# Router on raw rows in column groups, and the first layer norm's scale and shift regrouped

## The edit

The transposes take the raw residual rows, before any normalisation. The router weights are scaled by `ln1_g` and have the mean of each column taken away, so that the rows' own mean drops out; the reciprocal root and the constant from `ln1_b` are applied to the logits afterwards, ahead of one sigmoid for all tiles. The router multiplies 256 tokens at a time, its eight chunks spread over four groups of 32 output partitions (column groups), and a small matmul by `fold` sums the four groups and turns the logits. For all tiles VectorE takes the mean off and multiplies by `ln1_g` in one pass. Tiles 2 and 3 get root and `ln1_b` in one more VectorE pass; tiles 0 and 1 get the root on ScalarE and `ln1_b` by an accumulating transfer from GpSimd's queue. Two blank tiles are written by ScalarE in place of two transfers, the first split of an expert weight (`cast_lo(U_MOE)`) moves behind the lists, and five dummy fp32 matmuls are added. The bank plan, the buffers and the semaphores follow suit and are left out here.

```diff
@@ -553,6 +554,10 @@
 
     @block.sync
     def _(sp):
+        def store_x1(t):
+            sp.wait_ge(x1_ready[t], 1 if t >= 2 else 16)
+            sp.dma_start(x1_dram[tokens_of(t), :], x1[:, t, :]).then_inc(x1_stored, 16)
+
         def load(j, source, n, per=0, i=None):
 
             if RAW <= j < U_MOE:
@@ -568,14 +573,12 @@
                 sp.wait_ge(y_zeroed, 16 * 2 * TT)
             elif j == U_MOE + 3 * MORE:
 
-                sp.wait_ge(unit_used, U_MOE)
-                for q in range(2):
-                    sp.dma_start(xg[:, q, :], y_dram[tokens_of(q), :]).then_inc(xg_blank, 16)
-                sp.wait_ge(*filled(("x1T", TT - 1, 1)))
-                for t in range(TT):
-                    sp.wait_ge(x1_ready[t], 1)
-                    sp.dma_start(x1_dram[tokens_of(t), :], x1[:, t, :]).then_inc(x1_stored, 16)
-            elif j == U_MOE + 3 * MORE + 4:
+                store_x1(0)
+                store_x1(1)
+                sp.wait_ge(weighted, TT)
+                store_x1(2)
+                store_x1(3)
+            elif j == U_MOE + 3 * MORE + 3:
                 sp.wait_ge(gathered[0], 16)
             sp.dma_start(raw_slot(j).rearrange("p (c n) -> p c n", n=n), source).then_inc(
                 raw_there(j)[0], 16)
@@ -900,10 +903,8 @@
         def normalise(t):
 
             act.wait_ge(rstd_ready, 6 + t)
-            for half in range(2):
-                cols = slice(half * 512, (half + 1) * 512)
-                act.activation(x1n[t][:, cols], x1[:, t, cols], ACT.Identity, scale=rstd[:, t:t + 1],
-                               bias=mu_rstd[:, t:t + 1]).then_inc(normalised, 1)
+            act.wait_ge(weighted, t + 1)
+            act.activation(x1[:, t, :], x1[:, t, :], ACT.Copy, scale=rstd[:, t:t + 1]).then_inc(normalised, 1)
 
         def copy_x1T(t):
             for half in range(2):
@@ -912,28 +913,27 @@
                 act.copy(x1T[:, 4 * half:4 * half + 4, tokens_of(t)],
                          bank(name)[:].rearrange("p (c n) -> p c n", c=4)).then_inc(frees(name), 1)
 
-        def score(t):
-
-            if t == 0:
-                act.wait_ge(*drained("router_bias"))
-            act.wait_ge(*filled(("router", t)))
-            act.activation(scoresT[0:EXPERTS, tokens_of(t)], bank(("router", t))[0:EXPERTS, tokens_of(t)],
-                           ACT.Sigmoid, bias=router_col[0:EXPERTS, 0:1]).then_inc(frees(("router", t)), 1)
-
+        def copy_parts(pair):
+
+            cols = slice(256 * pair, 256 * pair + 256)
+            act.wait_ge(*filled(("router", pair)))
+            act.copy(logit_parts[:, cols], bank(("router", pair))[:, cols]).then_inc(frees(("router", pair)), 1)
+
+        copy_x1T(0)
+        copy_x1T(1)
         normalise(0)
         normalise(1)
-        copy_x1T(0)
-        normalise(2)
-        copy_x1T(1)
-        normalise(3)
         copy_x1T(2)
-        score(0)
         copy_x1T(3)
-        score(1)
+        copy_parts(0)
+        copy_parts(1)
+        act.wait_ge(logits_ready, 1)
+        act.activation(r_s[:].rearrange("p t g e -> p (t g e)"), r_sb[:].rearrange("p t g e -> p (t g e)"),
+                       ACT.Sigmoid).then_inc(scored, 1)
         cast_hi(U_MOE)
-        score(2)
-        score(3)
         cast_hi(U_MOE + 1)
+        for q in range(2):
+            act.activation(xg[:, q, :], iota[:, 0:1].to_broadcast([P, D]), ACT.Copy, scale=0.0).then_inc(xg_blank, 1)
         cast_hi(U_MOE + 2)
         cast_hi(U_MOE + 3)
 
@@ -1425,12 +1425,14 @@
             dve.bn_stats(stats[:, t, n, :], half).then_inc(dve_step, 1)
             step()
 
-        def scale_x1(t):
-
-            dve.wait_ge(normalised, 2 * t + 2)
-            dve.tensor_tensor(x1[:, t, :], x1n[t], ln1_g[:], ALU.mult).then_inc(scaled, 1)
-            dve.wait_ge(scaled, t + 1)
-            dve.tensor_tensor(x1[:, t, :], x1[:, t, :], ln1_b[:], ALU.add).then_inc(x1_ready[t], 1)
+        def weigh_x1(t):
+
+            dve.wait_ge(*filled(("x1T", t, 1)))
+            dve.scalar_tensor_tensor(out=x1[:, t, :], in0=x1[:, t, :], scalar=mv[:, t, 0:1], in1=ln1_g[:],
+                                     op0=ALU.subtract, op1=ALU.mult).then_inc(weighted, 1)
+
+        def per_chunk(at):
+            return vec[:, at:at + DC].unsqueeze(2).to_broadcast([P, DC, EXPERTS])
 
         for u in range(U_WO + 2, U_MOE):
             cast_lo(u)
@@ -1451,8 +1453,17 @@
         for t in range(TT):
             add_mixed(0, t)
         dve.wait_ge(late_loaded, 16 * 4)
-        dve.tensor_tensor(w_routed[:], w_router[:], vec[:, V_LN1G:V_LN1G + DC].unsqueeze(2).to_broadcast([P, DC, EXPERTS]),
-                          ALU.mult).then_inc(router_scaled, 1)
+        dve.memset(w_centred[:, :, EXPERTS:32], 0.0).then_inc(router_centred, 1)
+        dve.tensor_tensor(w_centred[:, :, 0:EXPERTS], w_router[:], per_chunk(V_LN1G), ALU.mult).then_inc(
+            dve_step, 1)
+        dve.tensor_tensor(w_biased[:], w_router[:], per_chunk(V_LN1B), ALU.mult).then_inc(dve_step, 1)
+        dve.wait_ge(dve_step, step(2))
+        dve.tensor_reduce(w_sums[:, 0, :], w_centred[:, :, 0:EXPERTS].rearrange("p c e -> p e c"), AX.X,
+                          ALU.add).then_inc(columns_summed, 1)
+        dve.tensor_reduce(w_sums[:, 1, :], w_biased[:].rearrange("p c e -> p e c"), AX.X, ALU.add).then_inc(
+            columns_summed, 1)
+        dve.tensor_reduce(fold[:], ident.rearrange("p (j m) -> p m j", m=32)[:, 0:EXPERTS, :], AX.X,
+                          ALU.add).then_inc(router_scaled, 1)
         dve.tensor_copy(before_r[:], before).then_inc(router_scaled, 1)
         dve.tensor_copy(ones_r[:], ones).then_inc(router_scaled, 1)
         dve.tensor_scalar(iota_one[:], iota, 1.0, None, ALU.add).then_inc(router_scaled, 1)
@@ -1471,12 +1482,21 @@
             dve.tensor_scalar(var_eps[:, t:t + 1], mv[:, t, 1:2], EPS, None, ALU.add).then_inc(var_ready, 1)
             if t == 1:
                 dve.wait_ge(*filled("router_bias"))
-                dve.tensor_copy(router_col[0:EXPERTS, :], bank("router_bias")[0:EXPERTS, 0:1]).then_inc(
+                dve.scalar_tensor_tensor(out=w_centred[:, :, 0:EXPERTS],
+                                         in0=bank("router_bias")[:, 0:EXPERTS].unsqueeze(1).to_broadcast(
+                                             [P, DC, EXPERTS]), scalar=-1.0 / D, in1=w_centred[:, :, 0:EXPERTS],
+                                         op0=ALU.mult, op1=ALU.add).then_inc(router_centred, 1)
+                dve.tensor_copy(router_row[:], bank("router_bias")[:, EXPERTS:2 * EXPERTS]).then_inc(
                     frees("router_bias"), 1)
-                scale_x1(0)
+                weigh_x1(0)
+                weigh_x1(1)
+        weigh_x1(2)
+        weigh_x1(3)
+        dve.wait_ge(weighted, TT)
         dve.wait_ge(rstd_ready, 6 + TT - 1)
-        for t in range(1, TT):
-            scale_x1(t)
+        for t in (2, 3):
+            dve.scalar_tensor_tensor(out=x1[:, t, :], in0=x1[:, t, :], scalar=rstd[:, t:t + 1], in1=ln1_b[:],
+                                     op0=ALU.mult, op1=ALU.add).then_inc(x1_ready[t], 1)
 
 
         def per_tile(row16):
@@ -1497,11 +1517,16 @@
             dve.wait_ge(dve_step, step())
 
         dve.wait_ge(router_scaled, 9)
-        cast_lo(U_MOE)
+        dve.wait_ge(rstd_ready, 6 + TT - 1)
+        dve.wait_ge(*drained("router_bias"))
         dve.wait_ge(*filled("r_s"))
-        scores = bank("r_s")[:, 0:TT * EXPERTS].rearrange("p (t g e) -> p t g e", t=TT, g=4)
-        dve.tensor_tensor(r_sb[:], scores, per_tile(b_router[:]), ALU.add).then_inc(dve_step, 1)
-        dve.tensor_copy(r_s[:], scores).then_inc(frees("r_s"), 1)
+        dve.tensor_tensor(r_sb[:], bank("r_s")[:, 0:TT * EXPERTS].rearrange("p (t g e) -> p t g e", t=TT, g=4),
+                          rstd[:].unsqueeze(2).unsqueeze(3).to_broadcast([P, TT, 4, 4]), ALU.mult).then_inc(
+            frees("r_s"), 1)
+        dve.wait_ge(*drained("r_s"))
+        dve.tensor_tensor(r_sb[:], r_sb[:], per_tile(router_row[:]), ALU.add).then_inc(logits_ready, 1)
+        dve.wait_ge(scored, 1)
+        dve.tensor_tensor(r_sb[:], r_s[:], per_tile(b_router[:]), ALU.add).then_inc(dve_step, 1)
         dve.wait_ge(dve_step, step())
         ranks(r_rank[:].rearrange("p t g e -> p (t g) e"), r_beats[:], r_sb[:].rearrange("p t g e -> p (t g) e"))
         dve.scalar_tensor_tensor(out=r_tmp[:], in0=r_rank[:], scalar=2.0, in1=r_sb[:], op0=ALU.is_lt,
@@ -1623,10 +1648,11 @@
         joint_lists(1, 1)
         dve.wait_ge(*drained("position"))
         dve.tensor_scalar(overflow[:], most[:], float(SLOTS), None, ALU.is_gt).then_inc(flag_ready, 1)
+        cast_lo(U_MOE)
         cast_lo(U_MOE + 1)
         cast_lo(U_MOE + 2)
+        split_xg(0, 0)
         cast_lo(U_MOE + 3)
-        split_xg(0, 0)
         make_joint(2, 0)
         make_joint(3, 1)
         for u in range(U_MOE + TT, U_MOE + 4 + M_AHEAD):
...
```

(146 more changed lines are left out.)

## The program it belongs to

```python
def layer_norm(x, g, b):
    mu = jnp.mean(xf, axis=-1, keepdims=True)
    var = jnp.mean(jnp.square(xf - mu), axis=-1, keepdims=True)
    y = (xf - mu) * lax.rsqrt(var + LN_EPS) * g + b
...
        x = layer_norm(ALPHA * x + m, ln1_g[l], ln1_b[l])
        f = grouped_moe(x, w_router, b_router, w_e1[l], w_e3[l], w_e2[l])
        x = layer_norm(ALPHA * x + f, ln2_g[l], ln2_b[l])
...
def grouped_moe(x, w_router, b_router, w_e1, w_e3, w_e2):
    s = jax.nn.sigmoid((xt @ w_router).astype(jnp.float32))
    sb = (s + b_router).reshape(-1, N_GROUPS, EXPERTS_PER_GROUP)
    group_score = lax.top_k(sb, TOP_K)[0].sum(-1)
    gmask = jnp.argmax(group_score, axis=-1)[:, None] == jnp.arange(N_GROUPS)
    masked = jnp.where(gmask[:, :, None], sb, -jnp.inf).reshape(-1, N_EXPERTS)
    _, idx = lax.top_k(masked, TOP_K)
```

## The kernel as it stood

| | before |
|---|---|
| time, median of 3 runs | 768.32 us (768.15 to 769.16) |
| time of the profiled execution | 769.48 us |
| span of the profiled execution | 767.7 us |
| TensorE busy | 738.3 us (96%) |
| VectorE busy | 602.8 us (79%) |
| ScalarE busy | 437.3 us (57%) |
| GpSimd busy | 71.0 us (9%) |
| mean granted TensorE clock | 0.993 of full speed |

### One profiled run, no edit

How to read it: one execution, slowest core, us unless ns; L and a number is a source line. 1 busy time by engine, 2 the same in 40 slices (tenths; PEclk the granted TensorE clock), 3 DMA queues, 4 the chain that set the end, 5 groups by cost and what they waited for, 6 DMA issues and landing times.

```text
span 767.7 us, 10774 instructions
## 1 busy us (share of the span) xinstructions
PE 738.3 (96%) x3578; PEld 610.7 (80%) x3578; DVE 602.8 (79%) x810; ACT 437.3 (57%) x597; POOL 71.0 (9%) x94
## 2 busy tenths in 40 slices
PE   3999999999999999999999989999999999999993
PEld 2888877888888888888888868888888888888882
DVE  5699977776668866534457888999999999999987
ACT  5522135648322244623231376888888888888884
POOL 5000000000000000000011111111111111110314
PEclk9999999999999999999999999999999999999998
DMA  9844657232344352323279678999999999999593
GB/s 294 244 99 98 202 142 206 81 111 83 110 133 115 109 165 83 110 88 105 84 255 352 219 273 308 380 379 383 388 386 382 393 393 375 398 388 382 180 209 115
DMA packets 137923, 176.58 MB, mean 230 GB/s; under 512 B 15467, under 2 KB 75607, under 8 KB 137863
## 3 DMA queue, kind: packets, MB, share of 16 engines
q1 hardware_dynamic: 129328, 156.00, 59.8%
q0 software_dynamic: 7616, 19.34, 8.2%
q10 hardware_dynamic: 934, 0.69, 0.3%
HBM read 165.11 MB, written 19.11 MB: 240 GB/s over the span
## 4 chain that ended last, share of the span: by engine, by line
PE 83%; DVE 8%; DMA 3%; ACT 2%; SPq 2%; issue 1%; POOL 0%; ACTq 0%; DVEq 0%
PE bank L1937 25%; PE bank L1939 25%; PE bank L1938 25%; PE bank L2229 3%; DMA raw<-in_w_in_dram 2%; DVE w_lo L1125 2%; SPq L621 1%; DVE conv L1195 1%; DVE conv_odd L1195 1%; PE bank L1932 1%; DMA x_in<-in_x_sample_dram 1%; PE bank L2155 1%; PE bank L2194 1%; PE bank L1973 1%; ACT probs L793 1%
## 5 line engine op out<-in xcount | busy, mean ns | idle before, releaser
L1125 DVE TENSOR_TENSOR w_lo<-raw,w_hi 128x1024 fp32r<-128x1024 f32 x103 | 125.1, 1221 | 78.8 <-ACT w_hi L741 78.6
L741 ACT CAST w_hi<-raw 128x1024 fp32r<-128x1024 f32 x103 | 107.0, 1048 | 102.7 <-PE bank L1939 98.8
L1937 PE MATMUL bank<-xT_hi,w_hi 128*128 128x512 f32 x352 | 139.0, 395 | 2.9 <-DVE xT_lo L1163 1.8
L1939 PE MATMUL bank<-xT_hi,w_lo 128*128 128x512 f32 x352 | 137.8, 391 | 0.0
L1938 PE MATMUL bank<-xT_lo,w_hi 128*128 128x512 f32 x352 | 137.6, 391 | 0.0
L1937 PEld LDWEIGHTS bank<-xT_hi,w_hi 128*128 128x128 f32 x352 | 66.5, 189 | 17.9 <-issue 3.5
L1937 PE MATMUL bank<-w_hi,xgT_hi 128*128 128x512 f32 x196 | 79.2, 404 | 0.0
L1939 PEld LDWEIGHTS bank<-xT_hi,w_lo 128*128 128x128 f32 x352 | 66.4, 189 | 14.0
L1938 PEld LDWEIGHTS bank<-xT_lo,w_hi 128*128 128x128 f32 x352 | 66.4, 189 | 13.3
L1939 PE MATMUL bank<-w_hi,xgT_lo 128*128 128x512 f32 x196 | 76.7, 391 | 0.0
L1938 PE MATMUL bank<-w_lo,xgT_hi 128*128 128x512 f32 x196 | 76.5, 390 | 0.0
(11 more groups left out here) (311 smaller groups left out, 1510.0 us busy)
## 6 DMA issues: line engine op xcount, KB each, us to landing
raw_more<-in_w_e_dram SPq DMA_DIRECT2D x48, 512.0 KB, 6.1
raw<-in_w_e_dram SPq DMA_DIRECT2D x48, 512.0 KB, 6.8
raw_late<-in_w_e_dram SPq DMA_DIRECT2D x48, 512.0 KB, 6.0
raw_rows<-in_w_e_dram SPq DMA_DIRECT2D x48, 512.0 KB, 6.9
raw<-in_w_in_dram SPq DMA_DIRECT2D x28, 512.0 KB, 6.5
raw<-in_w_gate_dram SPq DMA_DIRECT2D x24, 512.0 KB, 3.8
y_scratch<-zeros SPq DMA_DIRECT2D x8, 512.0 KB, 5.3
raw<-in_w_o_dram SPq DMA_DIRECT2D x8, 512.0 KB, 3.9
```

Of the source, the lines that this page charges most:

```text
L741: act.copy(hi_slot(j), raw_slot(j)).then_inc(hi_cast, 1)
L1125: dve.tensor_tensor(lo_slot(j), raw_slot(j), hi_slot(j).bitcast(F32), ALU.subtract).then_inc(lo_cast, 1)
L1937: pe.matmul(out, hi_l, hi_r, start=start, stop=False)
L1939: return pe.matmul(out, lo_l, hi_r, start=False, stop=stop)
```

## Measured

About level: a run takes 0.42% more time than it did.

The change made the kernel slower: 772.02 us median of 20 runs (768.78 to 774.47) against 768.13 us before (767.51 to 769.33), 3.9 us more by the medians; the ratio over all runs is 1.0042 with a 95% interval of 1.0031 to 1.0053. The runs of the changed kernel scatter, and the mean granted clock of TensorE with them: the eight runs at 0.990 of full speed or less took 772.0 to 774.5 us, and of the five at 0.994 or more four took 768.8 to 770.6 us. The profiled execution is one of the slower ones: 773.89 us, span 772.0 us, clock 0.988. What follows about the clock is read from it, and not every run lost as much.

A forecast was written before the change was run, and what follows sets the result against it. The prediction took the chain from last residual add to first gather as the bound, VectorE setting the time. Ranking 2.4 us earlier, less an estimated 0.5 us for the gather meeting weight loads, gave 766.4 us, range 765.2 to 768.6.

The forecast's parts named there:

- The column groups run side by side and the router leaves the path: Router before ranking: four column groups run together, 0.12 us per 128-column record before; even half of fourfold puts logits ahead of VectorE.
- VectorE then sets the first ranking step, at 449.2 us: Before ranking: last add about 441.6, statistics 1.8 us, four passes 4.9, small steps 0.9; ranking 2.4 us earlier than 451.63.
- which just hides: Second accumulating transfer before the gather: issued about 445 us, alone on its queue, about half of 10.1 us, delaying nothing.
- The half: Accumulating transfer alone on the queue: expected to land in about half the 10.1 us taken with others in flight.
- way to the other side: Gather waits for stores behind the second transfer; landing in 10.1 us, stores end about 460 us, kernel 769.9; slower 0.09.
- An earlier gather moves the end by as much: First gather to kernel end: experts keep TensorE busy throughout, so the end should move by as much as the gather.
- 0.5 us off for the gather meeting weight loads: At the first gather: 0.5 us, an estimate, taken off because stores start late and weight loads queued behind meet it.

## Afterwards

### Why the prediction was wrong

The forecast was 766.4 us, faster, within 765.2 to 768.6; the kernel took 772.02 us. The main cause is the second accumulating transfer (`ln1_b` onto tile 1). GpSimd issued it at 445.67 us and it landed at 452.35; the stores of three tiles queued behind it landed at 458.41, and the first gather, whose list had been ready since 455.51, could only be issued at 459.37. With nothing changed but this transfer's place, ahead of the roots of tiles 2 and 3 in GpSimd's order, the kernel took 766.64 us.

Point by point:

- *The column groups run side by side and the router leaves the path.* Right. 32 matmul records of 256 columns on four column groups took 2.07 us, 0.065 us each, where one record of 128 columns had taken 0.12 us.
- *VectorE then sets the first ranking step, at 449.2 us.* Right: 449.03 us. The last residual add came at 441.36 (forecast 441.6), and the four passes with the short wait between them took 5.2 us (forecast 4.9). This execution came to the stretch 0.36 us sooner than the one before, so the step's true gain is 2.2 us for the 2.4 forecast.
- *The second transfer, issued at about 445 us, lands in about half of the 10.1 us that four such transfers in flight had taken, "which just hides".* This is the step that failed, by the size of its terms. The forecast's figures put the landing at about 450 us and the end of the stores behind it some 5 us later, at about 455, just as the list is ready. All three terms were too small: the issue slipped to 445.67, the transfer took 6.68 us for some 5, and the three stores took 6.0 us from first issue (452.37) to last landing (458.41) for some 5. That is 3.4 us in sum, and the stores ended 2.9 us behind the list. The half did hold for the first transfer, alone in flight: 5.1 us. Why the second took longer stays open; the same transfer took 5.9 us in the kernel with 14 more dummy matmuls. The forecast had this chain as its way to the other side, and gave slower a chance of 0.09.
- *That way to the other side would put the gather behind 460 us and end at 769.9 us.* The gather came a little sooner than that, at 459.37, and still the time was 2.1 us longer, since a second cost was missed. The dummy matmuls ahead of the first expert had been counted for the old wait: they ended at 460.3 us, TensorE stood idle for 3.5 us, and its granted clock was 0.50 until about 470 us. With 14 more dummy matmuls the gather stayed late, the clock stayed at 1.00 through this stretch, and the kernel took 770.33 us. That this is near 769.9 is in part luck: counted from the first residual add, the gathered rows' transposes came only 0.9 us later than before, and 0.7 us more were lost behind them.
- *An earlier gather moves the end by as much.* Not quite. With the transfer moved and all counted from the first residual add, the first ranking step and the gathered rows' transposes both came 2.2 to 2.3 us earlier than in the kernel before, but the end only 1.6 us. The experts took most of the difference: 17.73 us each for 17.69 before, in the changed kernel and in all three kernels made from it, a term that the sum did not hold and whose cause is open.
- *0.5 us off for the gather meeting weight loads.* Where the transfer was moved the gathers landed in 3.2 to 3.5 us, as in the kernel before (3.3 to 3.4), so nothing was lost there. In the changed kernel the late gather did meet them: it landed in 4.42 us with the DMA engines 85% to 99% busy from 459 to 462 us, against 14% to 31% from 456 to 459 where the transfer was moved. The kernel with the moved transfer gained 1.98 us over the one before beside it (768.62 us), near the 1.9 forecast, but by luck: the 0.5 us did not arise, and the loss in the experts stood in its place.

The late issue has a cause of its own. The roots of tile 3 stand ahead of the transfer in GpSimd's order, and its two short instructions took 1.51 and 0.82 us there; those of tile 2, beside an idle VectorE and beside an add with one operand in PSUM, took 0.56 and 0.26 us. Both slow ones ran beside a VectorE pass of 1.28 us with two operands in SBUF. With both transfers left out they took 1.51 and 0.82 us as well, beside the same passes, so it was not the first transfer that slowed them. The Trainium skill, SBUF — State Buffer, section "SBUF: two separate sides", says that such a VectorE instruction and a GpSimd one that reads SBUF share a port pair, which one of them holds for a whole instruction. The trace agrees, with 1.51 for 0.56 us; no kernel was run with these passes elsewhere. The two slower instructions cost the transfer 1.5 us; had that alone been saved, the gather would still have waited for the stores' end (458.41 less 1.5 is 456.9, the list ready at 455.51).

### What to carry to other kernels

When work moves from an engine to a transfer, sum the whole chain behind it (issue, landing, the stores that wait for it, their landing) against the moment at which the next consumer is ready, and look at what stands ahead of the transfer in its queue's program order: here the place of one line was worth 5.4 us. Fill a wait of TensorE by the new schedule, not the old one: dummy matmuls that ended early cost the clock on top of the wait here, and 14 more of them took 1.7 us off the median. Where a gain depends on a guess such as "half of what four took together", the chance of the other side has to be as large as the doubt in that guess.

### What the runs showed of the hardware that was not expected

An accumulating transfer of 512 KB into SBUF kept the DMA engines busy at half the rate of a plain one, and the second one's end dragged. Windows of the kernel after (the last two columns are the share of the DMA engines and GB/s); the first transfer runs alone in 441 to 444, the second ends in 449 to 452.35, and in 454 to 455 only plain transfers run:

```profile
441.00:442.00 1.00, 1.00 (x10) 0.91 (x9) 0.64 (x1) 0.20 (x1) 0.54 (x2) 1.00 1.08 131
442.00:443.00 1.00, 1.00 (x10) 0.83 (x8) 0.93 (x3) 1.00 (x3) 0.00 (x0) 1.00 0.99 197
443.00:444.00 1.00, 1.00 (x18) 0.45 (x18) 0.96 (x3) 0.85 (x2) 0.71 (x1) 1.00 0.99 197
...
449.00:450.00 1.00, 1.00 (x4) 0.38 (x2) 0.93 (x7) 1.00 (x2) 0.00 (x0) 1.00 1.18 225
450.00:451.00 1.00, 0.56 (x2) 0.01 (x1) 0.90 (x5) 1.00 (x2) 0.00 (x0) 1.00 0.23 41
451.00:452.00 1.00, 0.94 (x3) 0.48 (x3) 0.90 (x9) 1.00 (x2) 0.00 (x0) 1.00 0.06 12
...
454.00:455.00 1.00, 0.51 (x4) 0.31 (x3) 1.00 (x3) 0.67 (x1) 0.00 (x0) 1.00 1.02 410
```

Busy engines moved 197 GB/s while accumulating and 410 GB/s in plain transfers. That the source is one row for all partitions is not the reason: the accumulating transfers at the end of the kernel, from `y_scratch` with a row of its own for each partition, moved 205 to 221 GB/s between 735 and 751 us with hardly anything else in flight. The second transfer's landing came some 2 us after the engines had gone nearly idle (12 GB/s in 451 to 452); why its last part was so late was not tried. The first, alone, landed in 5.1 us, less than half a microsecond after its data had stopped; the second in 6.7 us.

The low clock outlasted the idling that led to it. TensorE did nothing from 460.3 to 463.8 us; the granted clock still read 1.00 up to 463 us, 0.61 in the next microsecond, and then 0.50 for six microseconds in which the engine was fully busy again, so the price fell on the expert's first matmuls. The Trainium skill, TensorE: Matmul & The Clock Gate, Part 1, says that the clock follows how busy the engine has been recently; the trace agrees, with 0.50 behind 3.5 us of idling and 1.00 where dummy matmuls filled them.
